# Routing transposes ahead of the logits, 16 KB pieces for the second expert matrix, outputs per product

**Profiler page.** The page is one execution under the profiler, slowest core; times in us unless marked ns, Lnnn a source line. Parts: engine busy times, 40 slices in busy tenths (PEclk is TensorE's granted clock), DMA queues, the critical chain, the costliest instruction groups (busy, mean ns, idle before and its releaser), DMA issues.

```text
span 1285.4 us, 14781 instructions
## 1 busy us (share of the span) xinstructions
PE 1224.9 (95%) x6193; PEld 563.1 (44%) x6193; DVE 289.3 (23%) x690; ACT 203.4 (16%) x404; POOL 98.8 (8%) x189
## 2 busy tenths in 40 slices
PE   8999999999999999999999999898999989898986
PEld 5446888888533333333333333333332323232321
DVE  2997216413121012010111101010211101010101
ACT  3013537700211001010010101000000101010100
POOL 1474810000200000000000000000000000000000
PEclk9999999999999999999999999999999999999999
DMA  8831518364889999999999999999999999999994
GB/s 292 300 131 68 141 37 280 131 266 163 340 334 411 417 426 427 426 424 428 425 425 426 426 423 425 425 426 426 425 426 426 426 424 427 425 425 424 425 425 181
DMA packets 71416, 453.94 MB, mean 353 GB/s; under 512 B 15254, under 2 KB 17368, under 8 KB 38584
## 3 DMA queue, kind: packets, MB, share of 16 engines
q1 hardware_dynamic: 71200, 452.96, 86.2%
q10 hardware_dynamic: 152, 0.03, 0.0%
HBM read 449.70 MB, written 1.05 MB: 351 GB/s over the span
## 4 chain that ended last, share of the span: by engine, by line
PE 53%; DMA 33%; DVE 8%; SPq 2%; ACT 1%; issue 1%; POOL 1%; PEldq 0%; DVEq 0%; ACTq 0%; PEld 0%; POOLq 0%
DMA arena<-in_w_mlp 32%; PE ps L1278 22%; PE ps L1077 10%; PE ps L1313 7%; PE ps L1329 3%; PE ps L1252 3%; DVE arena L1454 3%; PE ps L1159 2%; SPq L410 2%; PE ps L1290 1%; PE ps L1298 1%; DVE sq L1454 1%; SPq L441 1%; PE ps L1357 1%; PE ps L913 1%
## 5 line engine op out<-in xcount | busy, mean ns | idle before, releaser
L1278 PE MATMUL ps<-arena 128*64 128x512 f32 x2048 | 471.5, 600 | 24.1 <-DMA arena<-in_w_mlp 22.7
L1278 PEld LDWEIGHTS ps<-arena 128*64 128x64 f32 x2048 | 137.8, 137 | 304.9 <-issue 265.7
L1313 PE MATMUL ps<-arena 128*64 128x512 f32 x1024 | 232.5, 598 | 14.7 <-DMA arena<-in_w_mlp 14.7
L1829 DVE TENSOR_SCALAR arena<-ps 128x512 f32<-128x512 f32 x32 | 22.1, 692 | 764.1 <-PE ps L1290 764.1
L1077 PE MATMUL ps<-arena 128*128 128x256 f32 x704 | 155.5, 380 | 1.0 <-ACT arena L724 0.9
L1077 PEld LDWEIGHTS ps<-arena 128*128 128x128 f32 x704 | 132.6, 190 | 21.6 <-issue 4.1
L1313 PEld LDWEIGHTS ps<-arena 128*64 128x64 f32 x1024 | 70.2, 136 | 163.2 <-issue 142.1
L934 PE MATMUL ps<-arena 128*128 128x512 f32 x224 | 96.7, 592 | 0.0
L1252 PEld LDWEIGHTS ps<-arena 128*128 128x128 f32 x480 | 55.8, 191 | 24.3 <-issue 24.3
L934 PEld LDWEIGHTS ps<-arena 128*128 128x128 f32 x224 | 42.2, 190 | 51.9 <-issue 51.9
L1329 PE MATMUL ps<-sq,arena 64*128 64x512 f32 x256 | 63.6, 615 | 0.7 <-ACT sq L835 0.7
(11 more groups left out here) (216 smaller groups left out, 665.4 us busy)
## 6 DMA issues: line engine op xcount, KB each, us to landing
arena<-in_w_mlp SPq DMA_DIRECT2D x192, 2048.0 KB, 40.1
arena<-in_w_in SPq DMA_DIRECT2D x10, 2048.0 KB, 7.8
arena<-in_w_mem_kv SPq DMA_DIRECT2D x2, 2048.0 KB, 11.3
arena<-in_w_br_swa SPq DMA_DIRECT2D x2, 2048.0 KB, 12.1
arena<-in_w_out SPq DMA_DIRECT2D x2, 2048.0 KB, 8.8
arena<-in_w_in SPq DMA_DIRECT2D x2, 1024.0 KB, 10.5
arena<-in_w_br_ssm SPq DMA_DIRECT2D x1, 2048.0 KB, 7.6
arena<-in_w_br_mem SPq DMA_DIRECT2D x1, 2048.0 KB, 7.8
```

The source lines that it names most:

```text
L1278: ins = mm(ps[SLOTS * h:SLOTS * h + SLOTS, H0 + n, :], hgT[:, k, SLOTS * par:SLOTS * par + SLOTS], w[:, 512 * q:512 * q + 512], start=(k = ...
L1313: ins = mm(ps[SLOTS * o:SLOTS * o + SLOTS, b, :], src[:, 2 * (q // 2) + i, SLOTS * (q % 2):SLOTS * (q % 2) + SLOTS], w[:, 512 * o:512 * o ...
```

**Timings so far.**

- median of 3 runs: 1287.83 us (1287.44 to 1289.21)
- profiled execution, its own time: 1287.12 us
- its span: 1285.4 us
- TensorE (PE) busy: 1224.9 us, 95%
- VectorE (DVE) / ScalarE (ACT) busy: 289.3 us, 23% / 203.4 us, 16%
- moved by the transfer engines: 453.94 MB, mean 353 GB/s
- chain that ended last, by engine: PE 53%, DMA 33%, DVE 8%
- expert matrices' part of the chain: 32% of the span

**Computes.**

```python
def moe_ffn(h, w_router, b_router, w1, b1, w2, b2):
    t = h.reshape(-1, d)                              # 256 tokens x 1024
    logits = (t @ w_router + b_router).astype(f32)
    top_vals, top_idx = lax.top_k(logits, TOP_K)      # 4 of 32 experts
    top_w = jax.nn.softmax(top_vals, axis=-1)
    comb = jnp.sum(jax.nn.one_hot(top_idx, N_EXPERTS, dtype=f32) * top_w[..., None], axis=1)
    for e in range(N_EXPERTS):
        hid = t @ w1[e] + b1[e]                       # w1[e]: 1024 x 2048 f32
        x_glu = jnp.minimum(hid[:, ::2], SWIGLU_LIMIT)
        x_lin = jnp.clip(hid[:, 1::2], -SWIGLU_LIMIT, SWIGLU_LIMIT)
        act = x_glu * jax.nn.sigmoid(SWIGLU_ALPHA * x_glu) * (x_lin + 1.0)
        y = act @ w2[e] + b2[e]                       # w2[e]: 1024 x 1024 f32
        out = out + comb[:, e:e + 1] * y.astype(f32)

def reference(...):
    ...                                               # norm, S5, windowed and memory attention, gates
    x = x + merged @ w_out[l]                         # the "output product" of the mixers
    x = x + moe_ffn(rmsnorm(x, ffn_norm_g[l], NORM_EPS), w_router[l], ...)
```

**Patch.** The transposes of the second token half's residual stand ahead of its logits, and the second gather of the first half and one of two `keep_clock` blocks are moved behind or dropped. The second matrix is cut so that a partition reads one piece of 16 KB per unit instead of two of 8 KB; a row's place in the contraction changes with it, so the activations are ordered four by four, and their transposes become 16 products of 64x64 blocks with the identity. The four additions of the end wait each for its own product, write to a tile of their own and are stored at once, inside each pass.

```diff
@@ -209,6 +209,7 @@
+        out_sb = at(155, TT, D)
...
-        actT = at(28, 4, P)
+        actT = at(28, KD, SLOTS)
...
-        actT_last = at(41, 4, P)
+        actT_last = at(41, KD, SLOTS)
...
@@ -428,17 +430,14 @@
             load_block(17)
 
             w1v = w_mlp1.rearrange("e (j p i) n -> e j p (i n)", p=P, i=2)
-            w2v = w_mlp2.rearrange("e (u q p i) n -> e u p q (i n)", p=P, q=2, i=2)
+            w2v = w_mlp2.rearrange("e (u p i) n -> e u p (i n)", p=P, i=4)
 
             def weights(m, e, j):
                 return w1v[e, j] if m == 1 else w2v[e, j]
 
-            def shaped(m, unit):
-                return unit if m == 1 else unit.rearrange("p (q n) -> p q n", q=2)
-
             def feed(u):
                 m, e = [f for f in FEED if FIRST_UNIT[f] <= u][-1]
-                sp.dma_start(shaped(m, units[u % UNITS]), weights(m, e, u - FIRST_UNIT[m, e]))\
+                sp.dma_start(units[u % UNITS], weights(m, e, u - FIRST_UNIT[m, e]))\
                     .then_inc(landed[u % UNITS], 16)
 
             wait_full(sp, "pv3")
@@ -473,6 +472,15 @@
                                                          if FIRST_UNIT[2, x] + W2_UNITS <= u - UNITS))
                 feed(u)
 
+            def store_outputs(p):
+
+                for t in range(TT):
+                    for n in range(2):
+                        sp.wait_ge(out_ready, p * (2 * TT) + (2 * t + n + 1))
+                        sp.dma_start(out[P * t:P * t + P, 512 * n:512 * n + 512],
+                                     out_sb[:, t, 512 * n:512 * n + 512]).then_inc(out_done, 16)
+
+            store_outputs(0)
             sp.wait_ge(count_ready, 1)
             most = sp.value_load(count[0:1, 0:1], min_val=0, max_val=SEQ)
             with sp.Fori(1, PASSES) as p:
...
-                            sp.dma_start(shaped(2, units[W1_UNITS + j]), w2v[e, j]).then_inc(again[W1_UNITS + j], 16)
+                            sp.dma_start(units[W1_UNITS + j], w2v[e, j]).then_inc(again[W1_UNITS + j], 16)
...
@@ -501,11 +509,9 @@
                         first_again(e + 1)
                         second_again(e)
                     second_again(EXPERTS - 1)
-            for t in range(TT):
-                for n in range(2):
-                    sp.wait_ge(out_ready, 2 * t + n + 1)
-                    sp.dma_start(out[P * t:P * t + P, 512 * n:512 * n + 512],
-                                 xres[:, t, 512 * n:512 * n + 512]).then_inc(out_done, 16)
+                    store_outputs(p)
+                    sp.wait_ge(out_done, (p + 1) * (16 * 2 * TT))
+                    sp.sem_inc(again_stored, 1)
             sp.wait_ge(out_done, 16 * 2 * TT)
 
 
@@ -1218,12 +1224,11 @@
             pe.wait_ge(h2_ready, 2)
             pe.wait_ge(onehot0_ready, 1)
             first_gather(0, 0, TB)
-            logits(1, range(4), ("hT10",))
             residual_transposes("hT11", 1, (4, 5))
             residual_transposes("hT12", 1, (6, 7))
+            logits(1, range(4), ("hT10",))
+            logits(1, range(4, KD), ("hT11", "hT12"))
             first_gather(0, 1, YB)
-            logits(1, range(4, KD), ("hT11", "hT12"))
-            keep_clock(bank("hT10"), 6)
             second_places()
             keep_clock(bank("hT10"), 6)
             pe.wait_ge(late_in, 4 * 16)
@@ -1293,16 +1298,20 @@
 
             def act_transposes(eg, par, c):
                 pe.wait_ge(act_ready, eg + (c + 1))
+                if not isinstance(eg, int):
+                    nc.tensor.transpose(ps[:, TB, 0:P], ident[:, :], ident[:, :])
                 for n in range(2):
-                    for j in range(2):
-                        ins = nc.tensor.transpose(ps[:, TB, P * (2 * n + j):P * (2 * n + j) + P],
-                                                  act_sb[:, par, n, P * j:P * j + P], ident[:, :])
+                    for j in range(4):
+                        for h in range(2):
+                            s, col = slice(SLOTS * h, SLOTS * h + SLOTS), SLOTS * (4 * n + j)
+                            ins = mm(ps[s, TB, col:col + SLOTS], act_sb[s, par, n, SLOTS * j:SLOTS * j + SLOTS],
+                                     ident[s, s], start=(n == 0 and j == 0), stop=(n == 1 and j == 3),
+                                     skip_group_check=True)
                 ins.then_inc(actT_full, 1)
 
             def second_matrix(eg, c, expert=None, between={}, src=actT, b=YB):
                 pe.wait_ge(actT_ready, eg + (c + 1))
                 for r in range(KD):
-                    q, i = r // 2, r % 2
                     if r % 4 == 0 and expert is None:
                         pe.wait_ge(again[W1_UNITS + r // 4], (eg + (c + 1 - EXPERTS)) * 16)
                         unit = units[W1_UNITS + r // 4]
@@ -1311,7 +1320,7 @@
                     w = unit[:, (r % 4) * D:(r % 4) * D + D]
                     for o in range(2):
                         ins = mm(ps[SLOTS * o:SLOTS * o + SLOTS, b, :],
-                                 src[:, 2 * (q // 2) + i, SLOTS * (q % 2):SLOTS * (q % 2) + SLOTS],
+                                 src[:, r, :],
                                  w[:, 512 * o:512 * o + 512],
                                  start=(r == 0), stop=(r == KD - 1), skip_group_check=True)
                     if r == 3:
@@ -1321,14 +1330,16 @@
                     if r in between:
                         between[r]()
 
-            def scatter(eg, par, c):
+            def scatter(eg, par, c, final=False):
 
                 pe.wait_ge(y_ready, eg + (c + 1))
                 for t in range(TT):
                     for h in range(2):
-                        mm(acc[t][h], scT[SLOTS * h:SLOTS * h + SLOTS, par, P * t:P * t + P],
+                        ins = mm(acc[t][h], scT[SLOTS * h:SLOTS * h + SLOTS, par, P * t:P * t + P],
                            y_sb[SLOTS * h:SLOTS * h + SLOTS, :], start=False, stop=False,
                            skip_group_check=True)
+                        if final:
+                            ins.then_inc(acc_full, 1)
 
             def moe(p, first_pass):
                 eg0 = p * EXPERTS
@@ -1406,16 +1417,15 @@
                     pair(p * 16 + 15, last=True)
                 second_matrix(eg0, EXPERTS - 1, EXPERTS - 1 if first_pass else None,
                               {3: lambda: scatter(eg0, 0, EXPERTS - 2)}, actT_last, H0)
-                scatter(eg0, 1, EXPERTS - 1)
+                scatter(eg0, 1, EXPERTS - 1, final=True)
 
             moe(0, True)
             pe.wait_ge(count_ready, 1)
             most = pe.value_load(count[0:1, 0:1], min_val=0, max_val=SEQ)
             with pe.Fori(1, PASSES) as p:
                 with pe.If(most > p * SLOTS):
+                    pe.wait_ge(out_ready, 2 * TT * p)
                     moe(p, False)
-
-            pe.drain().then_inc(acc_full, 1)
 
 
         @block.vector
@@ -1832,9 +1842,9 @@
                 V.scalar_tensor_tensor(hid_l, hid_l, 1.0, hid_g, op0=ALU.add, op1=ALU.mult).then_inc(moe_dve, 1)
                 dve.wait_ge(moe_dve, eg + (c + 1))
                 dve.wait_ge(sig_done, eg + (c + 1))
-                V.tensor_tensor(act_sb[:, par].rearrange("p n (i c) -> p n i c", i=2),
-                                hid_l.rearrange("p n (c i) -> p n i c", i=2),
-                                hid_s.rearrange("p n (c i) -> p n i c", i=2), ALU.mult).then_inc(act_ready, 1)
+                V.tensor_tensor(act_sb[:, par].rearrange("p n (i c) -> p n i c", i=4),
+                                hid_l.rearrange("p n (c i) -> p n i c", i=4),
+                                hid_s.rearrange("p n (c i) -> p n i c", i=4), ALU.mult).then_inc(act_ready, 1)
 
             def moe(p, first_pass):
                 eg0 = p * EXPERTS
@@ -1871,17 +1881,24 @@
                     pair(i * 2, i + p * 16)
                 pair(30, p * 16 + 15, last=True)
 
+            def outputs(p, first_pass):
+
+                if not first_pass:
+                    dve.wait_ge(out_done, p * (16 * 2 * TT))
+                for t in range(TT):
+                    for n in range(2):
+                        c = slice(512 * n, 512 * n + 512)
+                        dve.wait_ge(acc_full, p * (2 * TT) + (2 * t + n + 1))
+                        V.tensor_tensor(out_sb[:, t, c], acc[t][n], xres[:, t, c], ALU.add).then_inc(out_ready, 1)
+
             moe(0, True)
+            outputs(0, True)
             dve.wait_ge(count_ready, 1)
             most = dve.value_load(count[0:1, 0:1], min_val=0, max_val=SEQ)
             with dve.Fori(1, PASSES) as p:
                 with dve.If(most > p * SLOTS):
                     moe(p, False)
-            dve.wait_ge(acc_full, 1)
-            for t in range(TT):
-                for n in range(2):
-                    v = xres[:, t, 512 * n:512 * n + 512]
-                    V.tensor_tensor(v, acc[t][n], v, ALU.add).then_inc(out_ready, 1)
+                    outputs(p, False)
 
 
```

(1 more changed line is left out.)

**Effect.** The kernel needs nearly the same time, 0.43% less.

The changed kernel took 1282.25 us (median of 5 runs, 1281.45 to 1282.96) against 1287.83 us (5 runs, 1285.79 to 1289.49): a ratio of 0.9957, 95% interval [0.9946, 0.9968], or 5.5 us less. The profiled execution took 1281.45 us with a span of 1279.6 us.

A forecast was written before the change was run, and what follows sets the result against it. The prediction took the weight loads to bound the kernel from 362 us on. Restart -1.0, ring +1.0, pieces 0 and tail -3.4 summed to -3.4 us, giving 1284.4 us, range 1280.5 to 1287.2.

The forecast's parts named there:

- What bounds the kernel: From 362 us on: weight loads hold the kernel, transfer engines busy throughout at about 425 GB/s, TensorE working 186 of 200 us.
- The pieces: Second expert matrix's loads: 16 KB pieces per partition instead of 8 KB bring nothing visible, 0 us.
- The end: After TensorE's last product: additions and stores begin per product, empty passes follow, end near 1282 us; 3.4 us less.
- The restart: Loads' restart at 362.44 us: second logits no longer wait behind a gather of 1.06 us; 1.0 us less.
- The ring's stall: Activation transposes as 32 instructions: 0.3 to 1.4 us more per expert, carried by TensorE except about 410 us; 1.0 us added.
- The rival, that TensorE becomes the limit: Block products at 0.13 us each: 3.5 us more an expert, TensorE 31 against 29.7 us, about 1320 us; chance of slower 0.09.

**Why the prediction was right about the direction and missed the largest term.**

The main cause of the 5.5 us is the larger pieces of the second expert matrix. With them alone the kernel took 1285.16 us, a ratio of 0.9973 [0.9964, 0.9983], 3.5 us less; with them alone taken back from the changed kernel it took 1286.12 us instead of 1282.25. The second cause is the end: with the additions and stores moved alone it took 1284.75 us, 0.9978 [0.9968, 0.9989], 2.8 us less. The median of 1282.25 us lay in the range of 1280.5 to 1287.2, 2.1 us below the 1284.4 forecast. One term put at zero measured 3.5 us, and the other three each came out less favourable than forecast, by 0.2 to 0.9 us; that the total is off by only 2.1 us is partly luck.

**What bounds the kernel: held.** The prediction said that from 362 us on the loads set the time. From 440 to 1240 us the loads moved 425 GB/s in every run with 8 KB pieces, though TensorE's busy time in these 800 us went from 764 to 776 us with the block products. With 16 KB pieces they moved 427 or 428.

**The pieces: predicted 0, measured 3 to 4 us. This is the step that failed.** The prediction compared the arrival of one unit of the second matrix (4.85 us after the one before) with two of the first (5.00 and 4.81 us later) and saw no difference. Three arrivals that scatter by 0.2 us cannot show a cost of about 0.1 us per unit, and the cost is paid in 64 of the 192 units of 2 MB in which the matrices come. The packet records of the same trace had it: 314.2 ns for a packet of 8 KB and 615.4 ns for one of 16 KB, so 13 ns more for two small ones. A unit had 128 such pairs on 16 engines, 0.104 us, and 64 units make 6.7 us of every engine's time at most. In the steady rate, 425 against 428 GB/s, it showed as 0.7%. With the pieces alone the last unit was in 3.5 us earlier (1264.85 instead of 1268.38 us), although the 25th had been 0.8 us late (441.04 instead of 440.28 us): 4.3 us were gained in between. What made it late before 440 us, and where the rest of the 6.7 us went, stays open. The Trainium skill, page "DMA: Bandwidth & Descriptors", section "Why small descriptors are slow (HBM only)", tells of a fixed overhead per packet. The trace's 13 ns agree with that in kind; no run here took the 13 ns apart.

**The end: predicted -3.4, measured -2.8 us (the interval holds both).** The mechanism held: additions no longer wait for the empty passes, and the passes now come after them. From TensorE's last product to the end of the span were 9.56 us before, 6.80 in the changed kernel and 6.44 with the end changed alone; the prediction had 6.2 (1275.84 to about 1282). That the passes still cost is shown by the trace without the loops and the reading of their count: 4.45 us were left behind the last product, 2.35 less. The kernel then took 1280.19 us, 2.1 us less, a difference that four runs do not separate from noise by the two ratios' intervals. The Trainium skill, page "Runtime: NRT & Kernel Launch", section "Instruction fetch mechanics", says that a taken branch to code that isn't loaded makes the engine wait for it; the one wait of 3.33 us in TensorE's sequencer before, at the loop over the passes, would fit that, but no run took it apart.

**The restart: predicted -1.0, 0.6 us in the traces, not measurable in the time.** The prediction counted the whole gather of 1.06 us that stood ahead of the second logits. The ring's first request moved from 362.44 to 361.54 us, but 0.3 of these 0.9 us were there before the new order begins: from the product that counts the first half's chosen experts to the request it took 14.27 us before and 13.66 in the changed kernel, and 13.66 with the new order alone. With this order alone the kernel took 1288.03 us, ratio 0.9994 [0.9985, 1.0004].

**The ring's stall: predicted +1.0, measured +1.9 us by the ratio; the size was off, and so was the place.** The block products take 1.15 us instead of 0.66 per expert, 0.5 us more and in the forecast's 0.3 to 1.4. With the blocks alone the kernel took 1290.39 us, ratio 1.0015 [1.0005, 1.0025]; that interval reaches from 0.6 to 3.2 us and holds the forecast. The prediction let TensorE's slack carry the cost everywhere but about 410 us. The loads' landings show otherwise: held against the kernel with only the routing order changed, whose clock dipped as long, the blocks alone were 0.4 us later with 25 units in (442.42 against 441.98 us), of which the first request was 0.2, and 1.4 us later with the last unit in (1271.42 against 1270.07 us). Which stalls of the ring make the later 0.9 us was not separated. The rival, that TensorE becomes the limit and the time 1320 us, didn't occur: 32 instructions took 1.15 us, 36 ns each, not the 0.13 us of the 128-column products.

**The sum.** -3.5 (pieces) -2.8 (end) -0.8 (order) +1.9 (blocks) = -5.2 us by the ratios of the parts, against -5.5 measured; each part's interval is over 2 us wide, so the agreement is closer than these runs can promise.

**What to carry to other kernels.**

Where the transfer engines are the bound, compare the time of whole packets by size, not the arrival of single units: a cost of 2% on a third of the bytes is invisible in one arrival and is the largest term over 900 us. A cost on an engine whose mean busy share leaves slack is not free while loads wait for that engine to free their slots: 0.5 us per expert on TensorE cost 1.9 us here, and more of it behind the first experts than among them. Before a difference of 1 us is believed, compare the granted clock of the executions on both sides. Work that only steps through untaken branches belongs behind the results, and what it still costs there is found by leaving it out.

**What the runs showed of the hardware that was not expected.**

- Pieces of 8 KB are not yet free: 314.2 ns a packet against 615.4 ns for 16 KB, 2% per byte, on loads at 425 to 428 GB/s.
- The granted clock between 400 and 415 us differed between executions: 1.00 in one trace, 0.89 in three and 0.77 in four. In the kernel before TensorE waited 0.61 us for ScalarE at 403.8 us and then ran eight products with 32 rows; the clock was at 1.2 GHz for 3.4 us from 407.3 us on. With the end alone changed the same wait of 0.61 us and the same eight products were followed by no fall, and in four traces the clock was low for 6.8 us, so these products alone do not settle it. From 410 to 415 us the loads moved 397 GB/s in the trace with 1.00 and 190 to 262 in the four with 0.77. At 440 us the trace with 1.00 was 0.8 us ahead of the kernel before (0.89), and the one with the routing order alone (0.77) 1.7 us behind it, though its first request came 0.5 us earlier. So the dip can move the end by more than the restart, and hides it.
- The same shows in 43 executions of the kernel before: the twelve with a mean granted clock of 0.997 or more took 1287.6 us in the mean, the twelve with 0.994 or less 1289.3 us.
- VectorE's product that writes the activations four by four (the inputs read with a stride of four elements) took 1,096 ns on the mean instead of 692 with a stride of two. TensorE never waited for it between 405 and 1270 us.
- 64x64 products with the identity, two blocks of the array in turn, went at 36 ns per instruction (32 in 1.15 us).
